# A state-space mixer on one Trainium2 core: the causal mask product is issued for half of the heads only

## The chip, the cores and the metric

The kernel runs on one core of one Trainium2 chip. The metric is the time of one execution on the device, in microseconds (us); the median of the runs shown is taken. Engines are named as in the profile: PE is TensorE's matmul, PEld its weight load, DVE is VectorE, ACT is ScalarE, POOL is GpSimd, SP is SyncE, which issues most transfers.

## The reference, cut to what matters

The reference is two transformer blocks behind each other on 512 tokens of width 1024. The second holds a selective state-space mixer (SSD) with 32 heads of width 64. What concerns us is its part inside a chunk:

```python
a_cs = cumsum(dt * A)                    # negative terms: falls along the tokens
seg = a_cs[:, :, :, None] - a_cs[:, :, None, :]
decay = exp(where(causal, seg, -inf))    # per head: exp(a_cs[l] - a_cs[s]) for s <= l, else 0
cb = einsum('bclgn,bcsgn->bclsg', Cc, Bc)
y_diag = einsum('bclsg,bclsgr,bcsgrp->bclgrp', cb, decay, x)
states = einsum('bclgn,bclgr,bclgrp->bcgrpn', Bc, decay_to_end, x)
```

A, the decay rate, is negative, so `a_cs` falls from token to token, and for `s <= l` the exponent is at most zero. After the mixer come a gated norm, projections, and a mixture of 32 experts whose weights are read from HBM.

## The kernel before, in words

All five engines run one program each, written out by hand and joined by semaphores. Large products with fp32 operands are made of three fp32r matmuls (lines 184 to 186, `matmul3`), for which POOL splits each weight tile into a high and a low part (lines 1280 and 1283; line 1291 where ACT makes the high part on line 1701).

PSUM is used as two sets of four banks, taken in turn (class `Turns`). A product that takes a set waits until the readers of the product two turns before have freed it (semaphore `turn_free`), the whole set or bank by bank.

The mixer works in four chunks of 128 tokens (`for c in range(TT)`), here called chunks 0 to 3. In each chunk PE does, in this order:

- `spread(c, 0)` and `spread(c, 1)`, 16 heads each: for each of four banks one matmul of 128x512 writes the mask (0 or -1e30) for four heads (line 1055), and then 16 matmuls add row `a_cs[l]` of each head, the same in all partitions (line 1060).
- `tokens(n=256, banks=ALL)`: a gate projection, 96 matmuls of 256 columns, in eight groups of twelve; in the first four, group t waits for bank t of the set that `spread(c, 0)` used. It fills PE while ACT works.
- the product inside the chunk (line 1077, 128 matmuls), which waits for `m_ready` and `xd_ready` and for the set that `spread(c, 1)` used.
- from chunk 1 on, the product with the state (line 1084), and up to chunk 2 `products(c + 1)` (line 1047) and the new state (line 1094).

ACT turns each head's 128x128 block of PSUM into `decay` with one Exp whose bias is `-a_cs[s]` (line 1739). After each eight heads it counts `e_ready`. Behind the chunk's 32 heads it does Silu of the gate projection (line 1708), which takes another table. In chunk 3 four weight parts stand between (line 1701), for which POOL waits.

DVE multiplies each eight heads by `cb` (line 2280), which has the causal triangle in it already (line 2260), then makes `xe` (line 2282), the skip term (line 2283), from chunk 2 on adds the state's share of the chunk before (line 2267), then adds the product of line 1077 bank by bank (line 2290), scales that of line 1084 (line 2294), makes the next `cb` (line 2260), and renews the state (lines 2300 and 2306, or 2308 in chunk 0), each bank of which frees a bank for `spread(c + 1, 1)`.

Behind chunk 3 PE's next projection (a `tokens()`, line 184) takes the set that line 2290 reads, and the gating, norm and projections follow. At the end the experts run: SP issues the weights of a step when PE has done with the buffers (`gu_done`).

Of the kernel before, what the change touches and what calls it, by code (L numbers as in the profile page):

```python
# [9 lines left out]
ALU = mybir.AluOpType  # L10
ACT = mybir.ActivationFunctionType
AX = mybir.AxisListType

P = 128
S = 512
D = 1024
TT = S // P
# [34 lines left out]
BANKS = 4  # L52
# [120 lines left out]
def bc(ap, axis, n):  # L173

    a = ap.unsqueeze(axis)
    shape = list(a.shape)
    shape[axis] = n
    return a.broadcast_to(shape)
# [10 lines left out]
def program(nc, d, out):  # L189
# [12 lines left out]
    with ExitStack() as ctx:  # L202
# [29 lines left out]
        ps = [ctx.enter_context(nc.psum_tensor(f"ps{i}", [P, 4, 512], F32)) for i in range(2)]  # L232
# [21 lines left out]
        def at(name, kib, shape, dt=F32):  # L254
            size = int(np.prod(shape[1:])) * 4
            assert kib * 1024 + size <= ARENA * 1024, name
            return nc.alloc_sbuf_tensor_at(name, shape, dt, offset=base + int(kib * 1024))
# [26 lines left out]
        bias, bias_r = at("bias", 96, [P, 4, 256]), at("bias_r", 110, [P, 4, 256])  # L284
# [29 lines left out]
        decay = at("decay", 72, [P, 32, P])  # L314
# [5 lines left out]
        gate_out = [at(f"gate_out{i}", 100 + 4 * i, [P, TT, 256]) for i in range(1)]  # L320
        acs_rows = at("acs_rows", 114, [P, S])
        acs = at("acs", 116, [P, 4, TT, 32])
        mask_r, ident_r = at("mask_r", 112, [P, P], F32R), at("ident_r", 112.5, [P, P], F32R)
        sgb = at("sgb", 72, [P, KC, S])
        sz = [at(f"sz{g}", k, [P, TT, 512]) for g, k in enumerate((64, 48, 56, 88.25))]
# [44 lines left out]
        turn_free = [sem("turn_free0"), sem("turn_free1")]  # L370
# [25 lines left out]
        acs_ready, e_ready, m_ready = sem("acs_ready"), sem("e_ready"), sem("m_ready")  # L396
# [5 lines left out]
        acs_copied = sem("acs_copied")  # L402
# [206 lines left out]
        def _(pe):  # L609
# [154 lines left out]
            s = turns.take()  # L764
# [32 lines left out]
            s = turns.take()  # L797
            pe.matmul(ps[s][0:4, 1, 0:384], relb[:], bucket[:], start=True, stop=True)
            for g in range(4):
                last = pe.transpose(ps[s][:, 2, P * g:P * (g + 1)], wsp[:, g, :], ident[:])  # L800
# [6 lines left out]
            s = turns.take()  # L807
# [3 lines left out]
            for t in range(TT):  # L811
                last = pe.transpose(ps[s][:, 2 + t // 2, 256 + P * (t % 2):256 + P * (t % 2 + 1)], svT[:, P * t:P * (t + 1)], ident[:])
# [4 lines left out]
            s = turns.take()  # L817
# [111 lines left out]
            s = turns.take(())  # L929
# [120 lines left out]
            def spread(c, half):  # L1050

                s = turns.take(ALL)
                for b in range(4):
                    turns.bank(b, turns.k)
                    pe.matmul(ps[s][:, b, :].rearrange("p (h l) -> p h l", h=4), ident_r[:], bc(mask_r[:], 1, 4), start=True, stop=False)
                for j in range(4):
                    for b in range(4):
                        rows = slice(32 * b, 32 * (b + 1))
                        pick = 32 * b + 16 * half + 4 * b + j
                        last = pe.matmul(ps[s][:, b, P * j:P * (j + 1)], ident[rows, pick:pick + 1].broadcast_to([32, P]),  # L1060
                                         acs_rows[rows, P * c:P * (c + 1)], start=False, stop=(j == 3))
                last.then_inc(turn_full, 1)

            products(0)
# [2 lines left out]
            for c in range(TT):  # L1067
                tok = slice(P * c, P * (c + 1))
                for half in range(2):
                    spread(c, half)  # L1070
                tokens(n=256, banks=ALL)
                pe.wait_ge(m_ready, 4 * (c + 1))
                pe.wait_ge(xd_ready, c + 1)
                s = turns.take()
                for h in range(32):
                    for l in (slice(0, HD), slice(HD, P)):
                        last = pe.matmul(ps[s][l, h // 8, HD * (h % 8):HD * (h % 8 + 1)], decay[:, h, l], xd[:, h, :],  # L1077
                                         start=True, stop=True)
                last.then_inc(turn_full, 1)
                if c > 0:  # L1080
                    pe.wait_ge(st_ready, c)
                    s = turns.take()
                    for g in range(4):
                        last = pe.matmul(ps[s][:, g, :], cT[:, g, tok], state[:, 512 * g:512 * (g + 1)], start=True, stop=True)
                    last.then_inc(turn_full, 1)
                if c < TT - 1:
                    products(c + 1)
                    if c == TT - 2:
                        pe.drain().then_inc(bT_done, 1)
                    pe.wait_ge(xe_ready, c + 1)  # L1090
                    s = turns.take(ALL)
                    for g in range(4):
                        turns.bank(g, turns.k)
                        last = pe.matmul(ps[s][:, g, :], btok[:, c, P * g:P * (g + 1)], xe[:, 8 * g:8 * (g + 1), :],
                                         start=True, stop=True)
                    last.then_inc(turn_full, 1)
                    if c == TT - 2:
                        pe.drain().then_inc(btok_done, 1)
# [319 lines left out]
        def _(act_eng):  # L1418
# [310 lines left out]
            turns.skip()  # L1729
            A.wait_ge(acs_ready, 1)  # L1730
            A.activation(acs[:, 1], acs[:, 1], ACT.Exp)
            A.activation(acs[:, 2], acs[:, 0], ACT.Exp, scale=-1.0)
            A.activation(acs[:, 3], acs[:, 3], ACT.Exp).then_inc(e_ready, 1)
            for c in range(TT):
                for half in range(2):
                    s = turns.see()
                    for h in range(16):
                        hh = 16 * half + h
                        last = A.activation(decay[:, hh, :], ps[s][:, h // 4, P * (h % 4):P * (h % 4 + 1)], ACT.Exp,
                                            bias=acs[:, 0, c, hh:hh + 1])  # L1740
                        if h % 8 == 7:
                            last.then_inc(e_ready, 1)
                            A.drain().then_inc(turn_free[s], 1)
                        elif h % 4 == 3:
                            last.then_inc(turn_free[s], 1)
                if c == TT - 1:
                    A.wait_ge(w_used, JOB_LAST_Z - 1)
                    high_half(0)
                z_half(c)
                turns.skip(1 + (c > 0) + 2 * (c < TT - 1))  # L1750
# [99 lines left out]
        def _(V):  # L1850
# [391 lines left out]
            turns.skip(9)  # L2242
            s = turns.see()
            sums = ps[s][:, 0, 0:64 * TT].rearrange("p (c k h) -> p c k h", c=TT, k=2)
            V.tensor_scalar(acs[:, 0], sums[:, :, 0, :], -1.0, None, ALU.mult)
            V.tensor_copy(acs[:, 3], sums[:, :, 1, :])
            V.wait_ge(acs_copied, 1)
            V.drain().then_inc(turn_free[s], BANKS)
            V.tensor_tensor(acs[:, 1], acs[:, 3], acs[:, 0], ALU.add)
            V.wait_ge(mT_saved, 16)  # L2250
            V.tensor_scalar(mask_r[:], tri[:], -1.0, -NEG, ALU.add, ALU.mult)
            V.tensor_copy(ident_r[:], ident[:])
            V.drain().then_inc(acs_ready, 1)
            turns.skip(2)

# [388 lines left out]
```

## Time and profile before

| | us |
|---|---|
| median of 3 runs | 1325.18 (1324.61 to 1326.75) |
| span of the profiled execution, first to last instruction | 1311.2 |
| own whole time of that execution | not listed apart; the median less the span is 14.0 |
| PE busy | 1269.9 (97%) |
| POOL, DVE, ACT busy | 725.5, 640.5, 384.1 |
| the mixer's chunks, on PE | from 722.5 to 829.0 of the span |

Times within the execution are counted from the span's start. TensorE's granted clock has a mean of 0.996. A busy PE is not at its peak, since the ends of matmuls are modelled and neighbours overlap by some tenths of a us. Each fp32 matmul has two records, so 16 matmuls of line 1060 are counted as x32.

### The profile page before, as it was taken

The numbers are of one execution on the slowest core, as the hardware profiler recorded it, in microseconds if no ns is written. First come the engines' busy times: TensorE is split into PE (matmuls) and PEld (weight loads), VectorE is DVE, ScalarE is ACT, GpSimd is POOL, SyncE is SP. The second block draws the span as 40 slices with busy tenths as digits, with TensorE's granted clock in tenths as the row PEclk, the third lists the DMA queues.
The fourth block names the chain that finished last, engine by engine and source line by source line (L and its number), as shares of the span: only waits on it lengthen the run. The fifth ranks groups of instructions, "written<-read, shape, count | busy, mean of one in ns | idle before, by whom it ended". The sixth has DMA issues, their size and how long they took to land.

```text
span 1311.2 us, 19028 instructions
## 1 busy us (share of the span) xinstructions
PE 1269.9 (97%) x7452; PEld 919.5 (70%) x7452; DVE 640.5 (49%) x1030; ACT 384.1 (29%) x763; POOL 725.5 (55%) x750
## 2 busy tenths in 40 slices
PE   8999989999999999999999999999999899999997
PEld 7888768787788776888888887788878333333333
DVE  4252361448993584624865678843315432222225
ACT  5211272422332584112122654441004011111111
POOL 6677636576675401766774445666771565555430
PEclk9999999999999999999999999999999999999999
DMA  6623311433232200343321314632277599999965
GB/s 232 188 75 107 96 34 31 151 121 97 65 129 97 97 1 1 96 133 120 102 64 52 94 49 145 266 135 97 95 287 292 215 373 408 406 403 405 402 244 192
DMA packets 86557, 216.40 MB, mean 165 GB/s; under 512 B 24260, under 2 KB 33196, under 8 KB 72900
## 3 DMA queue, kind: packets, MB, share of 16 engines
q1 hardware_dynamic: 62844, 199.23, 41.3%
q0 software_dynamic: 14064, 8.45, 2.2%
q10 hardware_dynamic: 9560, 7.51, 1.8%
q8 instruction: 59, 0.97, 0.3%
q14 instruction: 30, 0.25, 0.1%
HBM read 252.85 MB, written 25.96 MB: 213 GB/s over the span
## 4 chain that ended last, share of the span: by engine, by line
PE 74%; DMA 10%; DVE 7%; ACT 3%; DVEq 2%; POOL 2%; issue 1%; SPq 1%; ACTq 0%; POOLq 0%
PE ps L184 18%; PE ps L185 17%; PE ps L186 17%; DMA w_gu<-w_up 9%; PE ps L1204 7%; PE ps L1219 3%; PE ps L872 2%; POOL w_lo L1283 1%; PE ps L993 1%; PE ps L1077 1%; PE ps L1001 1%; DVE pr L2166 1%; ACT pr L1465 1%; SPq L559 1%; PE ps L971 1%
## 5 line engine op out<-in xcount | busy, mean ns | idle before, releaser
L1280 POOL CAST w_hi<-stage 128x512 fp32r<-128x512 f32 (+1 forms) x280 | 176.8, 674 | 358.6 <-PE ps L186 348.8
L1283 POOL TENSOR_TENSOR w_lo<-stage,w_hi 128x512 fp32r<-128x512 f32 (+1 forms) x280 | 367.7, 1345 | 10.1
L184 PE MATMUL ps<-hi,w_hi 128*128 128x512 f32 (+1 forms) x608 | 236.8, 389 | 0.8 <-ACTq L1666 0.5
L186 PE MATMUL ps<-lo,w_hi 128*128 128x512 f32 (+1 forms) x608 | 235.0, 386 | 0.0
L185 PE MATMUL ps<-hi,w_lo 128*128 128x512 f32 (+1 forms) x608 | 235.0, 386 | 0.0
L184 PE MATMUL ps<-w_hi,hi 128*128 128x512 f32 (+1 forms) x488 | 176.1, 361 | 2.4 <-DVE xtok L2290 0.9
L186 PE MATMUL ps<-w_lo,hi 128*128 128x512 f32 (+1 forms) x488 | 174.7, 358 | 0.0
L185 PE MATMUL ps<-w_hi,lo 128*128 128x512 f32 (+1 forms) x488 | 174.7, 358 | 0.0
L1204 PE MATMUL ps<-w_gu,xT 128*64 128x512 f32 x736 | 164.7, 600 | 3.7 <-DMA w_gu<-w_up 3.3
L184 PEld LDWEIGHTS ps<-hi,w_hi 128*128 128x128 f32 x608 | 114.2, 188 | 27.4 <-issue 3.4
L186 PEld LDWEIGHTS ps<-lo,w_hi 128*128 128x128 f32 x608 | 114.2, 188 | 23.3
L185 PEld LDWEIGHTS ps<-hi,w_lo 128*128 128x128 f32 x608 | 114.2, 188 | 22.5
L1204 PEld LDWEIGHTS ps<-w_gu,xT 128*64 128x64 f32 x736 | 54.2, 138 | 97.3 <-issue 94.8
L2515 DVE TENSOR_TENSOR xT<-ps,ffn_kp 128x1024 f32<-128x1024 f32 x24 | 29.4, 1225 | 186.4 <-PE ps L1204 176.5
L184 PEld LDWEIGHTS ps<-w_hi,hi 128*128 128x128 f32 x488 | 92.2, 189 | 18.6 <-issue 1.9
L186 PEld LDWEIGHTS ps<-w_lo,hi 128*128 128x128 f32 x488 | 92.2, 189 | 13.5
L185 PEld LDWEIGHTS ps<-w_hi,lo 128*128 128x128 f32 x488 | 92.2, 189 | 13.1
L1219 PE MATMUL ps<-w_dn,actT 128*64 128x512 f32 x368 | 83.1, 592 | 1.7 <-DVE yl L2600 1.7
L1378 POOL DMA_INDIRECT y_scratch<-yg,out_u x22 | 22.4, 1018 | 80.9 <-ACT yg L1825 68.0
L1347 POOL DMA_INDIRECT xg<-rows_scratch,part_u x56 | 56.4, 1007 | 17.0 <-issue 16.0
L1219 PEld LDWEIGHTS ps<-w_dn,actT 128*64 128x64 f32 x368 | 28.1, 137 | 51.7 <-issue 51.5
L1840 ACT ACTIVATE sa<-ps 128x256 f32<-128x256 f32 (+1 forms) x24 | 9.1, 380 | 168.1 <-PE ps L1204 165.2
(487 smaller groups left out, 1787.6 us busy)
## 6 DMA issues: line engine op xcount, KB each, us to landing
stage<-w_in SPq DMA_DIRECT2D x84, 512.0 KB, 4.5
w_gu<-w_gate SPq DMA_DIRECT2D x32, 1024.0 KB, 13.4
w_gu<-w_up SPq DMA_DIRECT2D x32, 1024.0 KB, 16.0
w_dn<-w_down SPq DMA_DIRECT2D x32, 1024.0 KB, 11.9
stage<-w_out SPq DMA_DIRECT2D x16, 512.0 KB, 4.6
stage<-w_ssd_branch SPq DMA_DIRECT2D x16, 512.0 KB, 4.7
stage<-w_in SPq DMA_DIRECT2D x20, 256.0 KB, 3.1
stage<-w_attn_branch SPq DMA_DIRECT2D x8, 512.0 KB, 4.3
```

What stands on the lines that cost most here:

```text
L184: pe.matmul(out, x[0], w[0], start=first, stop=False)
L185: pe.matmul(out, x[1], w[0], start=False, stop=False)
L186: return pe.matmul(out, x[0], w[1], start=False, stop=last)
L559: sp.dma_start(w_gu[b][:, c], w[e].rearrange("(p k) n -> p k n", p=P)).then_inc(gu_in[b // 2], 16)
L872: last = pe.transpose(p_t[:, h % 2, P * kb:P * (kb + 1)], pr(b)[:, h, P * kb:P * (kb + 1)], ident[:])
L1204: last = pe.matmul(p_gu[h], xT[:, k, h], w_gu[b][:, :, k, :], start=(k == 0), stop=(k == KC - 1))
L1219: last = pe.matmul(p_dn[h, c, :], actT[:, f, h], w_dn[b][:, f, 512 * c:512 * (c + 1)], start=(f == 0), stop=(f == 1))
L1280: nc.gpsimd.tensor_copy(hi[:, b, k, 0:n], stage[:, b, k, 0:n])
L1283: last = nc.gpsimd.tensor_tensor(lo[:, b, k, 0:n], stage[:, b, k, 0:n], hi[:, b, k, 0:n].bitcast(F32), ALU.subtract)
L1347: nc.gpsimd.indirect_dma_start(xg[s % 3][:, HID * g:HID * (g + 1)], None, quarters, bass.IndirectOffsetOnAxis(ap=part_u[:, g, q:q + 1], ax ...
L1378: nc.gpsimd.indirect_dma_start(y_dram, bass.IndirectOffsetOnAxis(ap=out_u[0:p, q:q + 1], axis=0), yg[s % 3][0:p], None, bounds_check=2 * S ...
L2515: V.tensor_tensor(xT[:], ps[0][:, 2:4, :].rearrange("p c (k t) -> p (c k) t", t=P), bc(ffn_kp[:], 2, P), ALU.mult)\
```

## The change

Half 0 of each chunk (heads 0 to 15) gets no mask matmuls. Its blocks then hold `a_cs[l]` alone, and ACT makes two passes: Relu with scale -1 and bias `a_cs[s]`, head by head from PSUM, which gives `max(a_cs[s] - a_cs[l], 0)`, and then an Exp with scale -1 in place over eight heads at once (128x1024). Above the diagonal the result is 1 and not 0, and the triangle in `cb` takes it away. Half 1 keeps the mask. `acs[:, 0]` holds the plain sum now, and a new tile `acs_neg` the negated one for half 1. PE's wait ahead of the product inside the chunk is taken apart into one for each eight heads. On DVE the freeing of the set with the sums moves behind the copies and `acs_neg`.

```diff
+        acs_neg = at("acs_neg", 113, [P, TT, 32])
...
                 for b in range(4):
                     turns.bank(b, turns.k)
-                    pe.matmul(ps[s][:, b, :].rearrange("p (h l) -> p h l", h=4), ident_r[:], bc(mask_r[:], 1, 4), start=True, stop=False)
+                    if half == 1:
+                        pe.matmul(ps[s][:, b, :].rearrange("p (h l) -> p h l", h=4), ident_r[:], bc(mask_r[:], 1, 4), start=True, stop=False)
...
                         last = pe.matmul(ps[s][:, b, P * j:P * (j + 1)], ident[rows, pick:pick + 1].broadcast_to([32, P]),
-                                         acs_rows[rows, P * c:P * (c + 1)], start=False, stop=(j == 3))
+                                         acs_rows[rows, P * c:P * (c + 1)], start=half == 0, stop=half == 0 or j == 3)
...
-                pe.wait_ge(m_ready, 4 * (c + 1))
                 pe.wait_ge(xd_ready, c + 1)
                 s = turns.take()
                 for h in range(32):
+                    if h % 8 == 0:
+                        pe.wait_ge(m_ready, 4 * c + h // 8 + 1)
...
-            A.activation(acs[:, 2], acs[:, 0], ACT.Exp, scale=-1.0)
+            A.activation(acs[:, 2], acs[:, 0], ACT.Exp)
...
-                    for h in range(16):
+                    for h in range(16 if half == 1 else 0):
                         hh = 16 * half + h
                         last = A.activation(decay[:, hh, :], ps[s][:, h // 4, P * (h % 4):P * (h % 4 + 1)], ACT.Exp,
-                                            bias=acs[:, 0, c, hh:hh + 1])
+                                            bias=acs_neg[:, c, hh:hh + 1])
...
+                    for h in range(16 if half == 0 else 0):
+                        hh = 16 * half + h
+                        last = A.activation(decay[:, hh, :], ps[s][:, h // 4, P * (h % 4):P * (h % 4 + 1)], ACT.Relu,
+                                            scale=-1.0, bias=acs[:, 0, c, hh:hh + 1])
+                        if h % 8 == 7:
+                            A.drain().then_inc(turn_free[s], 1)
+                            some = decay[:, hh - 7:hh + 1, :]
+                            A.activation(some, some, ACT.Exp, scale=-1.0).then_inc(e_ready, 1)
                         elif h % 4 == 3:
                             last.then_inc(turn_free[s], 1)
...
-            V.tensor_scalar(acs[:, 0], sums[:, :, 0, :], -1.0, None, ALU.mult)
+            V.tensor_copy(acs[:, 0], sums[:, :, 0, :])
             V.tensor_copy(acs[:, 3], sums[:, :, 1, :])
-            V.wait_ge(acs_copied, 1)
-            V.drain().then_inc(turn_free[s], BANKS)
-            V.tensor_tensor(acs[:, 1], acs[:, 3], acs[:, 0], ALU.add)
+            V.drain()
+            V.tensor_tensor(acs[:, 1], acs[:, 3], acs[:, 0], ALU.subtract)
             V.wait_ge(mT_saved, 16)
             V.tensor_scalar(mask_r[:], tri[:], -1.0, -NEG, ALU.add, ALU.mult)
             V.tensor_copy(ident_r[:], ident[:])
+            V.tensor_scalar(acs_neg[:], sums[:, :, 0, :], -1.0, None, ALU.mult)
+            V.wait_ge(acs_copied, 1)
+            V.drain().then_inc(turn_free[s], BANKS)
             V.drain().then_inc(acs_ready, 1)
```

## Rows read from the trace of the kernel before

**Rows 1.** The page: busy time by engine; shares of the chain that ended last.
```profile
PE 1269.9 (97%) x7452; PEld 919.5 (70%) x7452; DVE 640.5 (49%) x1030; ACT 384.1 (29%) x763; POOL 725.5 (55%) x750
...
PE 74%; DMA 10%; DVE 7%; ACT 3%; DVEq 2%; POOL 2%; issue 1%; SPq 1%; ACTq 0%; POOLq 0%
```

**Rows 2.** The chain that ended last, through chunk 3: start us, us, what.
```profile
804.74 1.19 PE ps L1055 x4
...
814.59 1.56 ACT decay L1739 x6
...
816.18 1.23 DVE decay L2280
817.50 3.21 DVE xe L2282
...
827.42 1.88 DVE xtok L2290 x3
```

**Rows 3.** PE in order of time; in brackets idle time ahead and its releaser.
```profile
726.93 0.39 PE L184 MATMUL ps<-w_hi,hi 128*128 128x256 f32 x1
...
738.63 3.95 PE L1077 MATMUL ps<-xd,decay 128*64 128x64 f32 x128
...
777.16 2.34 PE L1055 MATMUL ps<-mask_r,ident_r 128*128 128x512 f32 x4
779.42 1.17 PE L1060 MATMUL ps<-acs_rows,ident 32*128 32x128 f32 x32
...
792.23 3.95 PE L1077 MATMUL ps<-xd,decay 128*64 128x64 f32 x128
...
829.95 0.50 PE L184 MATMUL ps<-w_hi,hi 128*128 128x512 f32 x1 [0.95 <-DVE xtok L2290]
```

**Rows 4.** ACT in order of time.
```profile
722.43 1.28 ACT L1731 ACT_TABLE_LOAD   x1
723.73 0.31 ACT L1731 ACTIVATE acs<-acs 128x128 f32<-128x128 f32 x1
...
724.84 9.05 ACT L1739 ACTIVATE decay<-ps,acs 128x128 f32<-128x128 f32 x32 [0.40 <-PE ps L1060]
...
792.33 1.03 ACT L1708 ACTIVATE gate_out<-ps 128x1024 f32<-128x1024 f32 x1 [4.28 <-PE ps L186]
...
794.01 1.28 ACT L1739 ACT_TABLE_LOAD   x1 [0.65 <-issue]
807.09 9.06 ACT L1739 ACTIVATE decay<-ps,acs 128x128 f32<-128x128 f32 x32 [11.80 <-PE ps L1060]
```

**Rows 5.** ACT around the Relus of an earlier stage.
```profile
294.39 1.86 ACT L1612 ACTIVATE rel<-ps 128x2048 f32<-128x2048 f32 x1
...
347.91 1.28 ACT L1624 ACT_TABLE_LOAD   x1
```

**Rows 6.** DVE in order of time.
```profile
722.36 0.69 DVE L2260 TENSOR_TENSOR cb<-ps,tri 128x512 f32<-128x512 f32 x1 [10.50 <-ACT xtok L1674]
...
776.42 2.48 DVE L2306 TENSOR_TENSOR state<-state,ps 128x512 f32<-128x512 f32 x4
...
787.97 2.31 DVE L2282 TENSOR_TENSOR xe<-xd,acs 128x2048 f32<-128x2048 f32 x1
...
796.23 2.48 DVE L2290 TENSOR_TENSOR xtok<-xtok,ps 128x512 f32<-128x512 f32 x4 [1.15 <-PE ps L1077]
```

**Rows 7.** DVE's waits, 716 to 832 us: total us, times, longest.
```profile
DVE xtok L2290 <- PE ps L1077: 5.6, 3, 2.2
DVE yoff L2294 <- PE ps L1084: 2.3, 2, 1.1
```

**Rows 8.** POOL in order of time, chunk 3.
```profile
817.03 16.37 POOL L1291 TENSOR_TENSOR w_lo<-stage,w_hi 128x512 fp32r<-128x512 f32 x8 [14.46 <-ACT w_hi L1701]
```

**Rows 9.** The experts: SP's issue of a step's weights; a wait in the chain.
```profile
1040.36 0.33 SPq L559 DMA_DIRECT2D w_gu<-w_gate  x1
...
1058.18 17.21 DMA w_gu<-w_up
```

More of the change, by code:

```diff
@@ L1743, in _ @@
                             A.drain().then_inc(turn_free[s], 1)
+                        elif h % 4 == 3:
+                            last.then_inc(turn_free[s], 1)
+                    for h in range(16 if half == 0 else 0):
[6 more added lines that the diff above has]
+                            A.activation(some, some, ACT.Exp, scale=-1.0).then_inc(e_ready, 1)
                         elif h % 4 == 3:
```

## The prediction, made before the result was known
> **What bounds the kernel now.** The page first: PE is busy 97% of the span and holds 74% of the chain that ended last [rows 1]. That invites the reading "work taken from PE is time won", and the reader should distrust it, because the share is a mean over stages. So next the chain itself, in the stretch of the change. In chunk 3 it leaves PE: from four mask matmuls and the sums it goes to ACT's 32 Exps, to DVE's last mask product, through `xe`, the skip term and the state's share, to the adding of line 2290, and only at 829.95 back to PE [rows 2]. PE's own row says the same: 0.95 us idle ahead of line 184, released by DVE line 2290 [rows 3]. Then the three engines in order of time, chunk by chunk. In chunks 0 to 2 DVE waits for PE ahead of line 2290, 5.6 us in three waits, 1.15 of it in chunk 2 [rows 6, 7], so there PE leads, and ACT's Exps lie under the gate projection. There is one exception: in chunk 2 the four mask matmuls of `spread(2, 1)` take 2.34 us, not 1.19 [rows 2, 3], since each waits for a bank that DVE's line 2306 frees (776.42 to 778.9) [rows 6]. So the mixer has two limits, PE in chunks 0 and 1, and in chunk 3 the line from ACT through DVE. The change takes from the first and gives to the second.
>
> **PE: what goes.** Four of eight mask matmuls in each chunk, 1.19 us a chunk as the chain has it [rows 2]; with overlaps I take 1.15, so 4.6 us over four chunks. The sums' matmuls stay the same in number; that they now start an accumulation I cost at nothing, since each writes the same columns.
>
> How much of it does PE keep as a lead, that is, how much earlier does the gate projection of a chunk end?
> - Chunk 0: the spreads end 1.15 earlier, but ACT starts no earlier than about 724.5, as it has the table load and three small Exps before (load at 722.43, first Exp at 723.73) [rows 4]. The gate projection runs from 726.93 to 738.63, eight groups of 1.46 [rows 3], and its third group needs bank 2, which ACT frees after 12 heads. Those are 12/32 of 9.05 = 3.4 plus the first big Exp, 1.03 (below), so near 729.0, where PE wants it at 726.93 - 1.15 + 2 x 1.46 = 728.7. That stall of 0.3 leaves a lead of 0.85.
> - Chunk 1: a further 1.15, but the second spread waits for DVE's state copies, which come only 0.85 earlier; about 0.1 to 0.2 is kept. Lead 0.95 to 1.0.
> - Chunk 2: the whole new 1.15 turns into waiting, since line 2306 already set the end of `spread(2, 1)` [rows 3, 6], and it is only as early as the chunk before made it. Lead about 1.0. The same at chunk 3 for `spread(3, 1)`.
>
> So of 4.6 us about 1.0 is a lead of PE at chunk 3's gate projection, and 3.6 goes into waits for DVE. ACT in chunk 3 is started by `spread(3, 0)`, which has the lead of 1.0 and its own missing masks, 1.15: 807.09 - 2.15 = 804.95.
>
> **ACT: what comes.** The 16 Relus replace 16 Exps of the same 128x128 shape from PSUM. ACT's pace here is 9.05/32 = 0.283 each [rows 4]; a Relu has no row of that shape, and its 128x2048 takes 1.86 us [rows 5], 0.91 ns for a column, which is no dearer than other functions. Bound for it: 0 to 0.02 a head; I take 0. New are two Exps of 128x1024 a chunk. Nearest row: Silu of 128x1024, 1.03 us [rows 4]; bounds 0.92 (the next instruction may start under its last tenth) and 1.1 (its source is SBUF, and a drain is ahead). I take 1.03, so 2.05 a chunk.
>
> The table is the dear part. Silu at the end of a chunk leaves its own table. The load for the Exps now comes at 794.01, right behind the Silu, and then ACT sits idle until the spread at 807.09 [rows 4]: the load is free. Loads are placed ahead of the first function that lacks its table, and Relu lacks none: at 294.39 it runs without a load, and the next load is at 347.91, for another function [rows 5]. So in chunks 1 to 3 the eight Relus run on Silu's table, and the load falls behind them, ahead of the first big Exp, onto the path: 1.28 us. In chunk 0 the table is there. If instead the load stayed ahead of the Relus, it would cost nothing.
>
> By row, the load takes 1.28 and the Exp behind it starts 0.02 after its end [rows 4]. The Trainium skill (ScalarE: Activation LUTs, What ACT_TABLE_LOAD costs) puts a further drain of 1.38 us to every switch, 2.66 in all; by that the sum would be that of rival 2 below. The rows of this stage show the load with no such drain behind it.
>
> ACT is thus longer by 2.05 in chunk 0 and by 3.33 in chunks 1 to 3.
>
> **Does that reach PE?** Chunk 0: ACT ends 1.7 late, DVE's next three steps too, and DVE reaches line 2290 at about 742.2, some 0.4 after PE's product ends; only one bank of it is wanted soon, so nothing lost. Chunk 1: ACT starts 1.65 to 2.0 earlier and ends about 1.5 late; DVE loses most of its 2.2 us of wait [rows 7] and is ready for line 2294 about 0.8 ahead of PE. Chunk 2: ACT ends about 1.2 late, DVE reaches line 2290 at 796.4 where PE's product ends at 795.2 (792.23 + 3.9 less the lead); it is done with it at 798.9, when PE's next product ends too (before, DVE waited 1.1 there [rows 7]). Nothing lost, and nothing in hand.
>
> Chunk 3: ACT ends at 804.95 + 9.06 + 3.33 + 0.05 = 817.4, against 816.15 before: 1.25 late. Everything behind is a chain without slack, the five steps of [rows 2], then PE at 829.95. POOL's low parts also start behind ACT [rows 8], 1.25 later, and run beside DVE's three long steps as before, so that DVE again takes 3.2 for `xe` [rows 2] and not the 2.3 of chunk 2 [rows 6]. Sum: PE starts line 184 at 831.2, 1.25 later than before, and waits there about 3 us instead of 0.95, since its own work is done 1.0 earlier.
>
> **The small edits.** On DVE one more 128x128 operation and a later freeing: DVE then waits 10.50 us for ACT [rows 6], and the next user of the set comes only behind a whole projection of 512 columns. Hidden; uncovered it would be 0.3. PE's waits for each eight heads: PE's product waits in any case for the set of `spread(c, 1)`, freed at ACT's end, and it comes 3 us after that. Nothing; uncovered it would be worth up to 1.2 a chunk.
>
> **Behind the mixer** PE is busy without gaps to speak of until the experts, whose weights SP issues when PE is done with a step (1040.36) and PE then waits 17 us for (1058.18) [rows 9]. Both hang on PE's time, so the delay is handed on whole.
>
> Total: 4.6 taken from PE, 3.6 of it spent in waits ahead of chunk 3, ACT 3.3 longer in chunk 3 against a start 2.15 earlier: +1.2 us. Span 1311.2 to 1312.4. With the 14.0 us that lie between the span and the median of the runs, unchanged, 1325.2 becomes 1326.4. A measurement tells 0.2%, 2.65 us, from no change, so this is "same".
>
> **The rivals.**
> 1. PE sets the pace and the whole 4.6 us arrives: 1320.6. For it: 97% busy [rows 1]. Against it: the chain of chunk 3 and the 2.34 us row. It would need the load hidden and DVE's line out of the way.
> 2. Slower: a table switch or a big Exp costs ACT some 1.4 us more a chunk. Chunk 2 has no slack, so the excess counts there and again in chunk 3, and beyond 0.8 in chunk 1 as well: 0.55 + 1.4 + 0.9 (less what overlaps) on top of 1.2, so about +4: 1329.3. It gets to 0.2% when the excess is about 0.7 a chunk. Against it: the 0.02 behind the load [rows 4]. For it: in-place operands and drains have no row here.
> 3. The load is placed ahead of the Relus (or hidden otherwise): ACT only 2.05 longer, chunk 3 ends 0.1 earlier than before: 1325.1.
> 4. DVE's long steps of chunk 3 change with POOL's: if POOL's later start let `xe` run at 2.3 instead of 3.2, 0.9 would come back: 1325.5.
>
> **Chances.** Forecast 0.55, rival 1 0.10, rival 2 0.14, rivals 3 and 4 together 0.16, the rest for something downstream that answers out of proportion. Range 1323.3 to 1329.3: it holds the forecast and rivals 3 and 4, and reaches to rival 2, and leaves out rival 1 and what lies beyond. Faster by over 0.2%: 0.13; within: 0.70; slower: 0.17.
>
> **What the profile after would show.** No line-1055 matmuls in half 0 (16 instead of 32). Two 128x1024 Exps a chunk near 1.03 us; in chunks 1 to 3 a 1.28 us load between the eighth Relu and the first big Exp. Mask matmuls of `spread(c, 1)` in chunks 2 and 3 taking 2.5 to 3.5 us. ACT's last Exp of chunk 3 near 817.4, PE idle about 3 us before line 184, which starts near 831.2. I am wrong if PE's idle there stays near 1 us, if the loads lie elsewhere, or if PE waits at line 1077.

## The result, and the profile after

| | before | after |
|---|---|---|
| median of the runs, us | 1324.86 (6 runs, 1323.69 to 1326.75) | 1327.78 (6 runs, 1326.84 to 1330.1) |
| ratio to before, 95% interval | | 1.0023 (1.0014 to 1.0033) |
| span of the profiled execution | 1311.2 | 1325.0 |

The kernel became slower by 0.23%, 2.9 us. The forecast was 1326.4 with a range to 1329.3, a ratio of 1.0009: the time fell into the range, the direction was right, and the loss was two to three times as large as forecast. "Slower by over 0.2%" had been given a chance of 0.17, "within 0.2%" one of 0.70.

The two spans can't be set against each other. The first profile of the kernel before had a shorter stage of the experts, as the windows from 1100 to 1200 us show. Columns: us, busy time (count) of PE, PEld, DVE, ACT, POOL, then PE's clock, DMA share, GB/s. Before:

```profile
1100.00:1200.00 100.00, 98.90 (x468) 37.06 (x466) 25.77 (x24) 15.23 (x27) 55.02 (x55) 1.00 1.02 405
```

After:

```profile
1100.00:1200.00 100.00, 98.21 (x450) 34.53 (x448) 23.25 (x22) 14.27 (x25) 55.29 (x55) 1.00 0.99 392
```

The weights came at 405 GB/s in the one and at 392 in the other; a second profile of the kernel before (experiment e1) had 389 and a span of 1324.1. So a few us are read from a piece of the trace that the change touches and the DMAs don't. I use one measure throughout, **the stretch**: from PE's first transpose ahead of the mixer to its first matmul of line 184 in 128x512 behind chunk 3. Before, that is 717.91 to 829.95 [rows 3], 112.04 us. After, it is 717.41 to 831.64, 114.23 us: 2.19 longer. From there to the router's first matmul (`w_rt`, line 1145, after the change 1148) it takes 165.97 us, before 165.91.

The page after:

```profile
PE 1272.0 (96%) x7436; PEld 913.4 (69%) x7436; DVE 642.7 (49%) x1031; ACT 391.6 (30%) x771; POOL 728.0 (55%) x750
...
PE 71%; DVE 9%; issue 5%; ACT 5%; another core or an unknown queue 4%; DVEq 2%; POOL 2%; DMA 1%; ACTq 0%; SPq 0%; POOLq 0%
```

PE has 16 records fewer, ACT is 7.5 us busier, and on the chain that ended last PE has 3% less, ACT and DVE 2% more each [rows 1]. DMA's 10% there are gone too, but that part of the chain lies in the experts, which the first profile of before ran faster.

ACT in order of time, chunk 3:

```profile
805.68 2.17 ACT L1751 ACTIVATE decay<-ps,acs 128x128 f32<-128x128 f32 x8 [13.35 <-PE ps L1062]
807.94 1.28 ACT L1756 ACT_TABLE_LOAD   x1
809.23 1.06 ACT L1756 ACTIVATE decay<-decay 128x1024 f32<-128x1024 f32 x1
810.20 2.15 ACT L1751 ACTIVATE decay<-ps,acs 128x128 f32<-128x128 f32 x8
812.45 1.06 ACT L1756 ACTIVATE decay<-decay 128x1024 f32<-128x1024 f32 x1
813.42 4.44 ACT L1742 ACTIVATE decay<-ps,acs_neg 128x128 f32<-128x128 f32 x16
```

This is the line of [rows 4] at 807.09 and its load at 794.01. The load has moved from behind the Silu, where ACT was idle, to between the eighth Relu and the first big Exp, where DVE waits for ACT. ACT now needs 805.68 to 817.86, 12.18 us, instead of 9.06.

PE in order of time:

```profile
717.41 1.91 PE L1020 MATMUL ps<-ident,xsT 128*128 128x128 f32 x16
...
742.49 3.67 PE L1097 MATMUL ps<-xe,btok 128*128 128x512 f32 x8 [0.18 <-DVE xtok L2305]
...
776.14 2.33 PE L1057 MATMUL ps<-mask_r,ident_r 128*128 128x512 f32 x4 [0.89 <-DVE state L2321]
...
800.42 3.67 PE L1097 MATMUL ps<-xe,btok 128*128 128x512 f32 x8 [0.74 <-DVE yoff L2309]
804.45 1.17 PE L1062 MATMUL ps<-acs_rows,ident 32*128 32x128 f32 x32 [0.36 <-issue]
806.07 1.69 PE L1057 MATMUL ps<-mask_r,ident_r 128*128 128x512 f32 x3 [0.45 <-DVE state L2321]
...
831.64 0.50 PE L184 MATMUL ps<-w_hi,hi 128*128 128x512 f32 x1 [2.91 <-DVE xtok L2305]
```

Set against [rows 3]: PE does less and waits more, in each chunk at another place, and 2.91 us instead of 0.95 ahead of line 184.

DVE in order of time, chunks 2 and 3:

```profile
788.93 2.65 DVE L2297 TENSOR_TENSOR xe<-xd,acs 128x2048 f32<-128x2048 f32 x1
791.50 2.82 DVE L2298 TENSOR_TENSOR xtok<-xtok,d_skip 128x2048 f32<-128x2048 f32 x1
794.25 2.82 DVE L2282 TENSOR_TENSOR xtok<-xtok,yoff 128x2048 f32<-128x2048 f32 x1
797.19 2.48 DVE L2305 TENSOR_TENSOR xtok<-xtok,ps 128x512 f32<-128x512 f32 x4
...
817.89 1.23 DVE L2295 TENSOR_TENSOR decay<-decay,cb 128x1024 f32<-128x1024 f32 x1 [1.06 <-ACT decay L1742]
819.21 3.22 DVE L2297 TENSOR_TENSOR xe<-xd,acs 128x2048 f32<-128x2048 f32 x1
...
829.11 2.48 DVE L2305 TENSOR_TENSOR xtok<-xtok,ps 128x512 f32<-128x512 f32 x4
```

In chunk 3 DVE's steps have their old lengths and stand 2.2 us later in the stretch [rows 2]. In chunk 2 `xe` takes 2.65 instead of 2.31 [rows 6], and the wait of 1.15 ahead of the four additions is gone: DVE comes to them 1.46 later in the stretch (79.78 against 78.32), and now it is PE that waits.

Where PE stands at each chunk's product (lines 1077 and 1080), in us from the start of the stretch:

| | chunk 0 | chunk 1 | chunk 2 | chunk 3 | line 184 |
|---|---|---|---|---|---|
| before | 20.72 | 45.14 | 74.32 | 103.51 | 112.04 |
| after | 19.86 | 44.61 | 73.79 | 103.74 | 114.23 |
| after less before | -0.86 | -0.53 | -0.53 | +0.23 | +2.19 |

So PE wins 0.86 in chunk 0, stands at only 0.53 in chunk 1 although four more masks went there, loses the rest in chunk 2's end and chunk 3, and chunk 3's long ACT work comes on top.

### The profile page after: what moved, and what is told of

The parts are those of the page before. It is cut to its first block, busy times and chain, and to the rows that moved or that the text cites. A ratio compares the mean times of both kernels' runs of the same rounds, so it can differ in the third digit from the quotient of the medians.

```text
span 1325.0 us, 19014 instructions
## 1 busy us (share of the span) xinstructions
PE 1272.0 (96%) x7436; PEld 913.4 (69%) x7436; DVE 642.7 (49%) x1031; ACT 391.6 (30%) x771; POOL 728.0 (55%) x750
## 4 chain that ended last, share of the span: by engine, by line
PE 71%; DVE 9%; issue 5%; ACT 5%; another core or an unknown queue 4%; DVEq 2%; POOL 2%; DMA 1%; ACTq 0%; SPq 0%; POOLq 0%
PE ps L184 17%; PE ps L186 17%; PE ps L185 17%; PE ps L1207 7%; PE ps L1222 2%; PE ps L873 2%; DVE ps L2511 1%; POOL w_lo L1286 1%; PE ps L994 1%; PE ps L1198 1%; ACT decay L1751 1%; ACT decay L1742 1%; PE ps L1097 1%; PE ps L1002 1%
## 5 line engine op out<-in xcount | busy, mean ns | idle before, releaser
L1286 POOL TENSOR_TENSOR w_lo<-stage,w_hi 128x512 fp32r<-128x512 f32 (+1 forms) x280 | 377.2, 1378 | 10.1
L1283 POOL CAST w_hi<-stage 128x512 fp32r<-128x512 f32 (+1 forms) x280 | 169.7, 648 | 355.6 <-PE ps L186 345.8
L1207 PEld LDWEIGHTS ps<-w_gu,xT 128*64 128x64 f32 x736 | 50.9, 137 | 95.8 <-issue 93.3
L1222 PE MATMUL ps<-w_dn,actT 128*64 128x512 f32 x368 | 89.4, 602 | 4.7 <-issue 2.7
```

The source lines that it names most:

```text
L1207: last = pe.matmul(p_gu[h], xT[:, k, h], w_gu[b][:, :, k, :], start=(k == 0), stop=(k == KC - 1))
L1222: last = pe.matmul(p_dn[h, c, :], actT[:, f, h], w_dn[b][:, f, 512 * c:512 * (c + 1)], start=(f == 0), stop=(f == 1))
L1283: nc.gpsimd.tensor_copy(hi[:, b, k, 0:n], stage[:, b, k, 0:n])
L1286: last = nc.gpsimd.tensor_tensor(lo[:, b, k, 0:n], stage[:, b, k, 0:n], hi[:, b, k, 0:n].bitcast(F32), ALU.subtract)
```

## The experiments

Diffs are against the kernel after, unless they say otherwise. Inserted lines shift the numbers of lines behind them. Each ratio is to the kernel before on the same chip.

**e1: the kernel before, once more.**

> The kernel before, unchanged, profiled once more. The stretch of the mixer, from the first transpose ahead of it (717.9 in the first profile) to the start of the projection behind chunk 3 (829.95), was 112.0 us before and is 114.2 after the change. My theory: this stretch repeats within 0.2 us (112.0), and the span comes out near 1322, because the first profile of the kernel before had an expert stage about 12 us shorter than the profile after, at a higher read rate (405 against 392 GB/s), which the timed runs do not show. Rival: the span is 1311 again; then the change costs 12 us in the experts, and the medians hide it.

Measured: 1325.87 us with a span of 1324.1, 1.8 apart. PE in order of time:

```profile
830.04 0.50 PE L184 MATMUL ps<-w_hi,hi 128*128 128x512 f32 x1 [0.94 <-DVE xtok L2290]
```

The stretch began at 718.00, so it is 112.04, the same to 0.01. From its start to the router's first matmul both profiles take the same too (277.95 and 277.89), so the 12.9 us between their spans lie behind it, and most of the 14.0 us of the prediction is the experts' stage of one execution.

**e2: the table loaded early.** A one-element Exp behind each Silu brings Exp's table back while ACT is idle.

```
                 z_half(c)
+                if c < TT - 1:
+                    A.activation(st[:, 9, 1:2], st[:, 9, 0:1], ACT.Exp)
```

> The changed kernel with one more Exp of a single column right behind the Silu of chunks 0 to 2, so that the table load lies in ScalarE's idle time again and the Relus run on Exp's table. My theory: ScalarE's work per chunk 1 to 3 is 1.28 us shorter; in chunk 2 VectorE gets back the 0.7 us that PE waits for at line 1097, in chunk 3 the whole 1.28 counts; the mixer's stretch falls by 2.0 from 114.2 to 112.2, and the time is that of the kernel before within 0.5 us. Rival, two passes are the cost and not the load: under 0.5 us comes back. Rival, a switch has a hidden drain of 1.4 us too: up to 4 us comes back.

Measured: 1327.02, ratio 1.0015 (1.0006 to 1.0023); stretch 112.50, 1.73 shorter than after. ACT in order of time, chunks 2 to 3:

```profile
793.38 1.28 ACT L1764 ACT_TABLE_LOAD   x1 [0.65 <-issue]
...
805.60 2.18 ACT L1751 ACTIVATE decay<-ps,acs 128x128 f32<-128x128 f32 x8 [10.72 <-PE ps L1062]
807.88 1.06 ACT L1756 ACTIVATE decay<-decay 128x1024 f32<-128x1024 f32 x1
```

The load is at 793.38 and the big Exp follows the Relus at once: 1.28 us off ACT's work in chunk 3. The other 0.48 is an earlier start: 805.60 is 87.79 into the stretch, where after has 88.27, since PE's 0.74 of waiting for DVE in chunk 2 is gone. PE's wait ahead of line 184 falls to 1.94:

```profile
830.31 0.50 PE L184 MATMUL ps<-w_hi,hi 128*128 128x512 f32 x1 [1.94 <-DVE xtok L2307]
```

The stretch is thus 0.46 longer than before, but the runs are 2.2 us longer, where 0.5 at most was expected. Windows behind line 184, columns as above:

```profile
830.00:832.00 2.00, 1.69 (x6) 1.38 (x7) 2.00 (x5) 0.00 (x0) 2.00 (x3) 0.83 0.76 254
832.00:834.00 2.00, 2.00 (x7) 1.52 (x6) 1.91 (x3) 0.00 (x0) 1.73 (x2) 0.50 0.68 262
```

Behind PE's idle 1.94 us the granted clock stood at 0.50 of full (1.2 instead of 2.4 GHz) for a piece, and PE then took 167.45 us from line 184 to the router's first matmul, not 165.97: 1.5 us that belong to no instruction of the change. That the other runs of e2 had such a piece is not shown.

**e3: the masks back, ACT's two passes kept.** This is the cost of the change without its gain.

```
-                    if half == 1:
+                    if half in (0, 1):
...
-                    ... start=half == 0, stop=half == 0 or j == 3)
+                    ... start=False, stop=(j == 3))
```

> The changed kernel with the mask matmuls of half 0 issued again; ScalarE keeps its two passes. It shows what the removed matmuls are worth while ScalarE and VectorE set the pace. My theory: PE's lead of about 1 us and the earlier start of ScalarE in every chunk go, and in chunk 2 VectorE falls behind by 2.4 us; the stretch becomes 117 to 118 us, 3 to 4 us more than after the change, 5 to 6 more than before. Rival, the matmuls lay in waits and their removal gave nothing: 114.2 to 114.7.

Measured: 1332.61, ratio 1.0056 (1.0043 to 1.0069); stretch 119.67 (717.17 to 836.84). PE's longest wait (total us, times, longest), then PE at the first spread and at chunk 2's state product:

```profile
PE ps L184 <- DVE xtok L2305: 3.9, 1, 3.9
```

```profile
721.77 1.17 PE L1057 MATMUL ps<-mask_r,ident_r 128*128 128x512 f32 x4 [1.29 <-ACTq L1678]
...
803.06 5.37 PE L1097 MATMUL ps<-xe,btok 128*128 128x512 f32 x8 [1.33 <-DVE yoff L2309]
```

The stretch is 1.7 above the upper end of what was expected. A piece at half clock lies in it, from 803 to 807: the state product took 5.37 there instead of 3.67. Less these 1.70 it is an estimated 118.0, 3.7 above after and 5.9 above before, as expected. (A second piece, from 838 to 842, lies behind line 184: from there to the router's first matmul it took 167.46.) So with the second pass in place the removal of the masks brings most of its 4.6 us; the second pass alone would cost 5.9, and the difference is the loss of 2.2.

**e4: the masks gone, one pass.** This is the gain without the cost: half 0 is a single Exp, as in half 1. It leaves out the Relu, so half 0 doesn't get the decay of the reference.

```
-                        last = A.activation(..., ACT.Relu, scale=-1.0, bias=acs[:, 0, c, hh:hh + 1])
+                        last = A.activation(..., ACT.Exp, bias=acs[:, 0, c, hh:hh + 1])
...
-                            A.activation(some, some, ACT.Exp, scale=-1.0).then_inc(e_ready, 1)
```

> The changed kernel with half 0 back to one pass: a single Exp per head of a_cs[l] + a_cs[s], which is not the decay of the reference; the rest of the computation stands. So PE is as after the change and ScalarE as before it. My theory: 16 matmuls fewer are worth 1.0 us of lead and let ScalarE start 2.15 us sooner in chunk 3, until PE's product with the state is the last thing: the stretch is 110.0 to 110.3, 1.8 to 2.0 us under the kernel before. Rival, PE sets the pace throughout: 4.6 us under the kernel before, 107.4.

Measured: 1324.67, ratio 0.9993 (0.9984 to 1.0001); stretch 111.93. PE, and two windows in chunk 2:

```profile
829.61 0.50 PE L184 MATMUL ps<-w_hi,hi 128*128 128x512 f32 x1 [0.18 <-DVE xtok L2304]
```

```profile
778.00:780.00 2.00, 2.00 (x33) 1.75 (x33) 2.00 (x1) 1.67 (x7) 0.00 (x0) 0.58 0.00 0
780.00:782.00 2.00, 2.00 (x17) 1.77 (x14) 2.00 (x3) 1.54 (x7) 0.00 (x0) 0.56 0.01 4
```

PE's clock stood near half here, and from chunk 1's product to chunk 2's PE took 30.73 us where before and after both have 29.18. Less that 1.55 the stretch is an estimated 110.4, 0.1 above what was expected. So with nothing added on ACT, the 4.6 us of masks bring 1.6 in the stretch, and 0.07% in the runs, at most 0.16% by the interval. The idle of 0.18 ahead of line 184 says that at this point ACT's line and PE are about even.

**e5, e6, e7: `xe` left out in chunk 3.** In the last chunk no state product reads `xe`, yet its 3.2 us on DVE lie on the chain [rows 2].

```
+                if c < TT - 1:
-                V.tensor_tensor(xe[:], xd[:], bc(acs[:, 1, c, :], 2, HD), ALU.mult).then_inc(xe_ready, 1)
+                    V.tensor_tensor(xe[:], xd[:], bc(acs[:, 1, c, :], 2, HD), ALU.mult).then_inc(xe_ready, 1)
```

e5 is the kernel after with this edit, e6 the kernel before with it, e7 e2 with it.

> The changed kernel without the making of xe in chunk 3, which nothing reads, since no state follows. It stands in VectorE's chain there with 3.22 us. My theory: that chain, from ScalarE through VectorE, is what makes the change slower, so PE's 2.91 us of waiting ahead of the projection go nearly whole: the stretch falls from 114.2 to 111.3 or 111.4, and the kernel is 0.5 to 1 us faster than the kernel before. Rival, something else holds PE there (POOL's low parts, or the gate's Silu): under 1 us comes back.

> The kernel before without xe in chunk 3. My theory: PE waits there for 0.95 us only, so that is all there is to gain: the stretch is 111.1, and the time 1 us less. Rival, VectorE's 3.2 us count whole: 108.8.

> The changed kernel with both: the early table load and no xe in chunk 3. My theory: with VectorE's chain gone in chunk 3 PE sets the end of the stretch, and the early load adds only the 0.7 us that PE loses to VectorE in chunk 2: 110.6 to 110.7, which is 1.3 to 1.5 us under the kernel before, 0.1%. It is then the fastest of the kernels that compute all. Rival, the two add up in full: 109.3.

| | stretch | median | ratio to before |
|---|---|---|---|
| e5 | 110.95 | 1323.86 | 1.0004 (0.9995 to 1.0013) |
| e6 | 110.53 | 1322.06 | 0.9992 (0.9983 to 1.0001) |
| e7 | 110.03 | 1323.48 | 0.9998 (0.9988 to 1.0007) |

PE in e5, then in e6:

```profile
828.62 0.61 PE L184 MATMUL ps<-w_hi,hi 128*128 128x512 f32 x1
```

```profile
826.67 2.31 PE L1084 MATMUL ps<-state,cT 128*128 128x512 f32 x5
828.42 0.79 PE L184 MATMUL ps<-w_hi,hi 128*128 128x512 f32 x1
```

The bracket is gone: with DVE's chain shorter by 3.2 us, PE no longer waits, and line 184 even starts 0.56 ahead of the modelled end of the matmuls before it (826.67 + 2.31 = 828.98). So the stretch came out 0.4 to 0.6 below "the old one less PE's idle" (e5: 114.23 - 2.91 = 111.32). In this setting PE alone decides the end, and the change still brings little: against e6's 110.53, e7 has 110.03 and e5, with the loads on its path, 110.95. So what PE keeps of the change is at most 0.5 here, not 4.6 and not 1.0. In the runs this gain is not found: beside a median of 1322.88 for the kernel before, e5 (expected 0.5 to 1 faster) is 1.0 slower and e7 (expected 1.3 to 1.5 faster) 0.6 slower, both within their intervals of no change; only e6 came out near its 1 us, at 0.8.

**e8: the kernel after, once more.**

> The changed kernel, unchanged, timed in more runs and profiled once more. The mixer's stretch is 2.2 us longer by the first profiles, the medians of the runs 2.9 apart, with an interval of 1.9 to 4.4. My theory: the stretch repeats at 114.2, unless a piece at half the granted clock falls into it, and the medians come out 2.2 to 2.7 apart. Rival, the loss is larger than the stretch and lies behind it: 3 or more.

Measured: 1329.87, ratio 1.0028 (1.0017 to 1.0040); the first transpose at 719.95, and PE at line 184:

```profile
834.23 0.50 PE L184 MATMUL ps<-w_hi,hi 128*128 128x512 f32 x1 [2.93 <-DVE xtok L2305]
```

The stretch is 114.28: the 2.2 us are found again. The medians, expected 2.2 to 2.7 apart, are 4.1 apart (1325.80 for the kernel before), as the rival had it; where the rest may lie is taken up below.

**e9: chunk 3 as before.** Masks and one pass in chunk 3, the new form in chunks 0 to 2.

```
-                    if half == 1:
+                    if half == 1 or c not in (0, 1, 2):
...
-                    for h in range(16 if half == 0 else 0):
+                    for h in range(16 if half == 0 and c in (0, 1, 2) else 0):
```

> The changed kernel with chunk 3 as it was: masks for both halves, one pass on ScalarE. Chunks 0 to 2 stay changed. My theory: the loss arises in chunk 3, where nothing hides ScalarE's 3.3 us; what chunks 0 to 2 leave is about 0.2 us late at chunk 3's first matmul (804.45 - 717.41 against 804.74 - 717.91), so the stretch is 112.2 to 112.3 and the time within 0.5 us of the kernel before. Rival, the loss grows evenly over the chunks: 113.5.

Measured: 1326.06, ratio 1.0000 (0.9991 to 1.0009); the first transpose at 718.59, stretch 113.04. PE in chunk 3:

```profile
806.42 1.19 PE L1057 MATMUL ps<-mask_r,ident_r 128*128 128x512 f32 x4
...
831.63 0.50 PE L184 MATMUL ps<-w_hi,hi 128*128 128x512 f32 x1 [0.95 <-DVE xtok L2305]
```

From the first mask to line 184 it is 25.21, exactly what before has (804.74 to 829.95 [rows 2, 3]); after has 27.19 from its first sums. Chunk 3 is the place of the loss. e9's chunk 3 still has PE's waits for each eight heads and `acs_neg`, so these small edits cost nothing there. The stretch is 0.8 above what was expected: a piece at half clock in chunk 2 put 1.53 on it (chunk 2's product came at 75.32, after has 73.79), and PE's wait of 0.74 in chunk 2 fell away in exchange.

**e10, e11, e12: the new form in chunks 0 and 1 only.** e11 is that alone (e9's edit with `(0, 1)`); e10 and e12 are the same kernel, with e2's early table and e5's edit besides.

> Masks gone and two passes in half 0 of chunks 0 and 1 only, where VectorE has room; the table load early; no xe in chunk 3. My theory: the lead of 0.5 us that chunks 0 and 1 give is kept, and chunks 2 and 3 run as in the kernel before without xe (stretch 110.5), so 110.0, 2.0 us under the kernel before, with less waiting on PE than where all four chunks are changed (110.0 too). Rival, masks gone in chunks 2 and 3 matter as well: 110.5 or more.

> Masks gone and two passes in half 0 of chunks 0 and 1 only; no other edit to the changed kernel, so the table load is late in chunk 1 and xe is made in chunk 3. My theory: PE's lead of 0.53 us at chunk 1's product is kept through chunks 2 and 3, which run as before, and VectorE's chain in chunk 3 starts 0.5 us sooner: the stretch is 111.5, 0.5 us under the kernel before, too little for the timed runs to tell. Rival, VectorE's later end in chunk 1 eats the lead in chunk 2: 112.0 or more.

> The kernel of the run before last once more (chunks 0 and 1 only, early table load, no xe in chunk 3). Its stretch was 111.1 us with a piece at half the granted clock in chunk 0. My theory: without such a piece it is 110.0, and the ratio to the kernel before is again 0.998 to 0.999. Rival, the gain of 0.9989 was chance: 1.000.

| | first transpose | chunk 3's product | stretch | median | ratio to before |
|---|---|---|---|---|---|
| e10 | 718.55 | 104.11 | 111.13 | 1324.60 | 0.9989 (0.9980 to 0.9999) |
| e11 | 717.68 | 103.02 | 111.52 | 1325.03 | 1.0000 (0.9991 to 1.0009) |
| e12 | 717.40 | 103.02 | 110.04 | 1323.54 | 0.9989 (0.9980 to 0.9998) |

PE at line 184 in e11 and in e12:

```profile
829.20 0.50 PE L184 MATMUL ps<-w_hi,hi 128*128 128x512 f32 x1 [0.92 <-DVE xtok L2305]
```

```profile
827.44 0.79 PE L184 MATMUL ps<-w_hi,hi 128*128 128x512 f32 x1
```

e11 is where the balance reads most plainly: chunk 3 is reached at 103.02 instead of 103.51, so the masks of chunks 0 and 1 bring 0.49 that lasts, and the stretch is shorter by just that, 0.52. In the runs half a microsecond isn't seen. e10 missed its 110.0 by the 1.1 us of a piece at half clock in chunk 0 (near 724 to 727), and its repeat e12 met it. e12 is faster than both kernels, by 0.11% against before; most of its 2.0 us of stretch are the `xe` left out (e6 alone has 1.5), and its ratio and e6's overlap.

## Why the prediction was right or wrong, step by step

**The order of things: right.** PE leads in chunks 0 and 1, ACT and DVE set the end of chunk 3, and with ACT's work as before most of the 4.6 us turns into waiting (e4: 1.6 arrive). Line 184 was forecast 1.25 later with 3 us of idle ahead; it came 2.19 later in the stretch, with 2.91.

**ACT: 3.33 a chunk forecast, 3.12 measured in chunk 3.** The Relus keep the Exps' pace (8 in 2.17), a big Exp takes 1.06, and the load falls between, 1.28, in chunks 1 to 3 (e2 takes it away). Rival 3 is out. By the rule that the Trainium skill gives (ScalarE: Activation LUTs, What ACT_TABLE_LOAD costs) a further drain of 1.38 would come with each switch; the rows show the load 0.09 behind the Relus' end (805.68 + 2.17, then 807.94) and the Exp 0.01 behind the load's (807.94 + 1.28, then 809.23), and this trace doesn't agree with it. Rival 2, which rested on such an excess, is out as a mechanism, though its time (1329.3) is close to e8's.

**The failed step: "spread(3, 0) has the lead of 1.0 and its own missing masks, 1.15: 2.15 earlier".** Counted from the start of the stretch ACT began chunk 3 at 88.27, before at 89.18: 0.91 earlier. Both terms were too large.
- *The lead was 0.04, not 1.0.* Chunk 2's state product ends 86.68 into the stretch after (800.42 + 3.67) and 86.72 before (800.96 + 3.67). In chunk 0 the lead was 0.86, as forecast (0.85), but for another reason (below). Then "one bank is wanted soon, so nothing lost" failed: PE stood 0.18 at 742.49 for DVE's additions, which took 0.34 of the lead, and the state copies behind them came late for chunk 1's second spread, so that 0.53 was left, not 0.95 to 1.0. In chunk 2 "nothing lost, and nothing in hand" failed by its second half: with nothing in hand, DVE's three long steps took 2.65, 2.82 and 2.82 instead of 2.31, 2.48 and 2.48, and PE stood 0.74. I had priced those steps from the chunk before the change, where POOL did something else.
- *The masks brought 0.86, not 1.15.* Before, the sums start 1.22 behind the end of the state product (800.96 + 3.67, then 805.85), with the masks between; after, 0.36 (804.09, then 804.45).

PE before, in chunks 0 and 3, then PE after in chunk 0:

```profile
722.51 1.16 PE L1055 MATMUL ps<-mask_r,ident_r 128*128 128x512 f32 x4 [1.29 <-ACTq L1675]
...
800.96 3.67 PE L1094 MATMUL ps<-xe,btok 128*128 128x512 f32 x8 [0.26 <-issue]
...
805.85 1.17 PE L1060 MATMUL ps<-acs_rows,ident 32*128 32x128 f32 x32
```

```profile
722.23 1.17 PE L1062 MATMUL ps<-acs_rows,ident 32*128 32x128 f32 x32 [1.50 <-ACTq L1678]
```

Where the sums open a spread, they start later than the masks did: 0.36 behind the state product instead of 0.11 in chunk 3 (masks at 804.74), and after an idle of 1.50 instead of 1.29 in chunk 0. e3, the kernel after with its masks back, has 1.29 there, so this is not DVE's later freeing. The prediction had costed the sums' new start at nothing; it costs 0.2 at these two places, and why is not shown. It also makes the 0.85 of chunk 0 luck: the forecast was 1.15 less a stall of 0.3 in the gate projection, and that took 11.71 us (725.56 to 737.27), before 11.70 [rows 3], so there was no stall. The projection simply started only 0.87 earlier.

With the measured terms the prediction's own sum holds: 3.12 - 0.04 - 0.86 = 2.22, against 2.19 found.

**What ran beside DVE in chunk 2.** POOL in order of time, before and then after:

```profile
786.68 8.66 POOL L1280 CAST w_hi<-stage 128x256 fp32r<-128x256 f32 x4 [15.61 <-PE ps L186]
```

```profile
785.65 2.11 POOL L1283 CAST w_hi<-stage 128x256 fp32r<-128x256 f32 x4 [14.42 <-PE ps L186]
787.90 9.75 POOL L1286 TENSOR_TENSOR w_lo<-stage,w_hi 128x256 fp32r<-128x256 f32 x4
```

Before, POOL's casts lay beside DVE's long steps and were stretched to 8.66. After, they were done (2.11) before these steps, and the low parts came to lie beside them. Two things moved them apart: POOL started 0.53 earlier in the stretch, and DVE's `xe` 1.46 later, the greater part by far, as ACT ended 1.39 later (70.09 against 68.70). The other runs' chunk 2 shows the same (starts in us from the start of the stretch):

| | POOL's casts | DVE's `xe` | `xe`, skip term, state's share |
|---|---|---|---|
| before | 68.77 | 70.06 | 2.31, 2.48, 2.48 |
| e11 | 68.27 | 69.23 | 2.31, 2.48, 2.48 |
| e2 | 68.24 | 70.17 | 2.31, 2.48, 2.82 |
| after | 68.24 | 71.52 | 2.65, 2.82, 2.82 |
| e3 | 69.93 | 74.41 | 2.65, 2.82, 2.81 |

e11 has PE's lead and not ACT's longer work in chunk 2, and DVE keeps its old lengths; e3 has ACT's longer work and no lead, and DVE is slow. In e2 POOL changes from casts to low parts in the middle, and DVE's next step changes with it. DVE, then POOL:

```profile
790.22 2.48 DVE L2300 TENSOR_TENSOR xtok<-xtok,d_skip 128x2048 f32<-128x2048 f32 x1
792.62 2.82 DVE L2284 TENSOR_TENSOR xtok<-xtok,yoff 128x2048 f32<-128x2048 f32 x1
```

```profile
786.05 4.51 POOL L1283 CAST w_hi<-stage 128x256 fp32r<-128x256 f32 x4 [15.00 <-PE ps L186]
790.71 6.70 POOL L1286 TENSOR_TENSOR w_lo<-stage,w_hi 128x256 fp32r<-128x256 f32 x4
```

So DVE's long steps are 0.34 us longer each beside the low parts than beside the casts; no run moved POOL alone. Rival 4 was right that POOL and DVE can trade here, but it happened in chunk 2 and cost time.

**The other steps.** 16 mask matmuls stand in the stretch, as forecast. Those of the second spread in chunk 2 took 2.33 with 0.89 of idle ahead, 3.2 from where they could start, and those in chunk 3 2.8 from the end of the sums (805.62 to 808.41), within the 2.5 to 3.5 forecast, but with idle time apart. PE doesn't wait at line 1080. Rival 1 is out (e4 to e7). "With the 14.0 us between the span and the median, unchanged" was a wrong reading: 1.8 us lie outside the span (1326.84 less 1325.0), and the rest was one execution's faster experts. It did no harm, as it stood on both sides.

**From 2.2 us of stretch to 2.9 and 4.1 of median.** The stretch in e8 says 2.2, the medians 4.1 (1329.87 against 1325.8). The profile lists the mean clock of each run: 0.9933 on average in e8, 0.9948 in the runs of before beside it. Within the runs of one kernel, those of before at 0.994, 0.995 and 0.996 have means of 1326.2, 1325.4 and 1324.9, and those of e8 at 0.992 and 0.995 have 1331.2 and 1327.6: 0.5 to 1.2 us for each 0.001. So 0.0015 goes with 0.8 to 1.8 us, and 1.9 are missing. At one and the same clock, 0.995, the two differ by 2.2 (1327.6 and 1325.4), which is the stretch; at 0.994 the only run of e8 lies 3.7 above. The profiled execution of e8, 1331.96 long, has a piece at half clock far ahead of the change (columns as for the windows above):

```profile
506.00:508.00 2.00, 2.00 (x7) 1.61 (x7) 0.74 (x3) 1.43 (x7) 0.00 (x0) 0.50 0.00 0
```

Its mixer begins at 719.95, that of the other profiles between 717.17 and 718.59. That the longer waits of PE cause the lower clock isn't shown; e2's piece at half clock stood right behind such a wait, but e5, with no wait there, has the lowest mean (0.9923). Nor do the masks settle it: e3, with all of them, has the mean of the kernel before beside it (0.9942 and 0.9943) and e2, e4, e5 and e7, without them, are 0.0008 to 0.0024 below theirs, but so is e6, which has them, by 0.0009. This part stays open.

## What to carry to other kernels

Work taken from the engine with the largest share is a lead that must be carried through every later hand-over: check at each one whether the other engine has slack, and price that engine's steps with what will run beside them at the new time, not with the old row. A lead carried on paper through three chunks should be counted at its last place, where the engine that sets the end is started. And when a function that needs no table load, as Relu here, is put ahead of one that does, the load moves behind it, here onto the path; a one-element call of the later function in an idle place takes it off again (1.28 us in chunk 3).

## What the runs showed of the hardware that was not expected

- The granted clock dropped to half (1.2 of 2.4 GHz) for single pieces: inside the stretch in the profiles of e3, e4, e9 and e10, right behind it in e2 and e3, far ahead of it in e8, and at none of these places in before, e1, after, e5, e6, e7, e11 and e12. One piece cost 1.1 to 1.7 us (1.1 in e10, 1.5 in e9, e4 and e2, 1.7 in e3), as much as the effect under study, and e10 and e12, the same kernel, differ by 1.1 us of stretch for it.
- Four casts of 128x256 on POOL took 8.66 us beside DVE's long steps and 2.11 ahead of them, and DVE's steps of 128x2048 took 2.31 and 2.48 beside these casts, 2.65 and 2.82 beside POOL's low parts of 128x256, and 3.22 and 3.37 beside those of 128x512.
- Where the sums opened a spread in chunks 0 and 3, they started 0.21 to 0.25 us later than the masks in the same place.
- The same weights came at 405, 392 and 389 GB/s in three executions; two of them, of the same kernel, differ by 12.9 us of span for it.
